# A two-layer decoder trunk: passages by token tile, a plain fp32 first feed-forward step, and split weights in units of 2048 columns

**Trace summary.** The page is one execution under the profiler, slowest core; times in us unless marked ns, Lnnn a source line. Parts: engine busy times, 40 slices in busy tenths (PEclk is TensorE's granted clock), DMA queues, the critical chain, the costliest instruction groups (busy, mean ns, idle before and its releaser), DMA issues.

```text
span 1560.0 us, 20189 instructions
## 1 busy us (share of the span) xinstructions
PE 1494.3 (96%) x7163; PEld 1208.3 (77%) x7163; DVE 1273.0 (82%) x1438; ACT 959.0 (61%) x1100; POOL 3.9 (0%) x48
## 2 busy tenths in 40 slices
PE   6999899999999999999999999999999999999894
PEld 5775699996875788888878878878878888887683
DVE  4656887774454799999999999999989999989997
ACT  1123444442121588787788778878778878877673
POOL 0000000000000000000000000000000000000000
PEclk9999999999999899999999999999999999999998
DMA  9994379876473299899989989989989999998960
GB/s 352 395 338 157 135 270 320 310 276 255 179 277 109 70 372 369 322 352 374 350 326 373 372 300 371 373 305 371 369 307 365 372 335 343 368 371 301 329 231 29
DMA packets 200574, 471.66 MB, mean 302 GB/s; under 512 B 6608, under 2 KB 31294, under 8 KB 200522
## 3 DMA queue, kind: packets, MB, share of 16 engines
q1 hardware_dynamic: 197824, 466.64, 81.8%
q10 hardware_dynamic: 2698, 4.33, 0.8%
HBM read 469.91 MB, written 1.05 MB: 302 GB/s over the span
## 4 chain that ended last, share of the span: by engine, by line
PE 90%; DVE 5%; ACT 2%; issue 1%; DMA 1%; SPq 0%; DVEq 0%; ACTq 0%
PE ps L1485 23%; PE ps L1486 23%; PE ps L1487 23%; PE ps L1354 5%; PE ps L1438 2%; PE ps L1574 2%; PE ps L1479 2%; PE ps L1344 2%; PE ps L1605 2%; DVE low L1071 1%; DMA raw<-in_w_ada_dram 1%; PE ps L1649 1%; PE ps L1299 1%; PE ps L1286 0%; PE ps L1654 0%
## 5 line engine op out<-in xcount | busy, mean ns | idle before, releaser
L1071 DVE TENSOR_TENSOR low<-raw,w_hi 128x1024 fp32r<-128x1024 f32 x672 | 791.1, 1221 | 45.5 <-ACT w_hi L687 29.0
L687 ACT ACTIVATE w_hi<-raw 128x1024 fp32r<-128x1024 f32 x672 | 703.4, 1061 | 157.5 <-PE ps L1487 152.1
L1485 PE MATMUL ps<-w_hi,h_lo 128*128 128x512 f32 x896 | 356.8, 398 | 4.4 <-DVE low L1071 2.9
L1486 PE MATMUL ps<-low,h_hi 128*128 128x512 f32 x896 | 351.8, 393 | 0.0
L1487 PE MATMUL ps<-w_hi,h_hi 128*128 128x512 f32 x896 | 349.2, 390 | 0.0
L1485 PE MATMUL ps<-w_hi,hid_lo 128*128 128x512 f32 x536 | 210.5, 393 | 4.7 <-DVE low L1071 1.6
L1486 PE MATMUL ps<-low,hid_hi 128*128 128x512 f32 x536 | 210.2, 392 | 0.0
L1487 PE MATMUL ps<-w_hi,hid_hi 128*128 128x512 f32 x536 | 208.7, 389 | 0.0
L1485 PEld LDWEIGHTS ps<-w_hi,h_lo 128*128 128x128 f32 x896 | 168.4, 188 | 47.6 <-DVE low L1071 8.5
L1487 PEld LDWEIGHTS ps<-w_hi,h_hi 128*128 128x128 f32 x896 | 168.2, 188 | 37.8
L1486 PEld LDWEIGHTS ps<-low,h_hi 128*128 128x128 f32 x896 | 168.4, 188 | 33.6
(11 more groups left out here) (287 smaller groups left out, 1295.5 us busy)
## 6 DMA issues: line engine op xcount, KB each, us to landing
raw<-in_moe_w_gate_dram SPq DMA_DIRECT2D x56, 2048.0 KB, 7.8
raw<-in_moe_w_up_dram SPq DMA_DIRECT2D x56, 2048.0 KB, 7.9
raw<-in_moe_w_down_dram SPq DMA_DIRECT2D x56, 2048.0 KB, 7.7
raw<-in_w_ada_dram SPq DMA_DIRECT2D x20, 2048.0 KB, 10.9
raw<-in_w_in_dram SPq DMA_DIRECT2D x6, 2048.0 KB, 17.2
raw<-in_ffn_w_gate_dram SPq DMA_DIRECT2D x11, 1024.0 KB, 9.3
raw<-in_ffn_w_up_dram SPq DMA_DIRECT2D x11, 1024.0 KB, 11.6
raw<-in_ffn_w_down_dram SPq DMA_DIRECT2D x11, 1024.0 KB, 11.2
```

The lines of the kernel that those rows point to most:

```text
L687: act.activation(w_hi[:, (FF_UNITS + k) % SRING, :], raw[moe_slot(m)][:, (k % 4) * UNIT:(k % 4 + 1) * UNIT], ACT.Copy).then_inc(unit_hi, 1)
L1071: dve.tensor_tensor(low[moe_slot(m)][:, part], raw[moe_slot(m)][:, part], w_hi[:, q, :].bitcast(F32), ALU.subtract).then_inc(unit_lo, 1)
L1485: pe.matmul(o, x_lo, hi, start=first, stop=False, skip_group_check=True)
L1486: pe.matmul(o, x_hi, lo, start=False, stop=False, skip_group_check=True)
```

**Old kernel.**

| what | us |
|---|---|
| time, median of 3 runs | 1567.15 (1565.25 to 1567.71) |
| profiled execution, time | 1562.09 |
| its span | 1560.0 |
| TensorE busy | 1494.3 (96%) |
| VectorE busy | 1273.0 (82%) |
| ScalarE busy | 959.0 (61%) |
| mean granted TensorE clock, as a share | 0.985 |

**Task.**

```python
for l in range(DEPTH):
    mod = (c_act @ w_ada[l] + b_ada[l])[:, None, :]
    shift1, scale1, gate1, shift2, scale2, gate2 = jnp.split(mod, 6, axis=-1)
    h = x * (1 + scale1) + shift1
    y = hybrid_mixer(h, cos, sin, w_in[l], ..., w_o[l])      # attention and short convolution
    x = layer_norm(DEEPNORM_ALPHA * x + gate1 * y, ln1_g[l], ln1_b[l])
    h = x * (1 + scale2) + shift2
    if l % 2 == 0:   # (silu(h @ wg) * (h @ wu)) @ wd, 2816 hidden columns
        f = swiglu(h, ffn_w_gate[i], ffn_w_up[i], ffn_w_down[i])
    else:            # 8 experts of 3584 hidden columns, two chosen per token
        f = top2_moe(h, moe_router_w[i], moe_router_b[i], moe_w_gate[i], moe_w_up[i], moe_w_down[i])
    x = layer_norm(DEEPNORM_ALPHA * x + gate2 * f, ln2_g[l], ln2_b[l])
```

**Patch.** A unit is now 2048 columns, the ring of hi parts has three, and what follows certain units is renumbered. The first feed-forward step multiplies plain fp32, tile by tile. Layer norm, transposes and modulation go tile by tile, and the layer norm half by half of the columns; the output projection and the last down projection signal each half. The scatter of an expert item moves behind the first unit of the next. VectorE's residual and fold work of the last item moves ahead of the items and behind the last unit. There are fewer or other filler matmuls, the load of x comes after two more weight loads, and one row of the first modulation product is summed on VectorE instead of TensorE. `moe_acc` is cleared by GpSimd.

```diff
-UNIT = 1024
-SRING = 4
-HEAD = 4
+UNIT = 2048
+SRING = 3
+HEAD = 3
-FF_UNITS = 6 * FF_STEPS
-E_UNITS = 12 * E_STEPS
+FF_UNITS = 3 * (FF_STEPS - 1) + 1
+E_UNITS = 6 * E_STEPS
...
+PE_ROWS = (1, 2, 3)
...
 def moe_first_unit(j):
-    return 0 if j == 0 else 8 + 12 * (j - 1)
+    return 0 if j == 0 else 4 + 6 * (j - 1)
...
+        HT, HT2 = (0, 8, 20, 32), (0, 8, 12, 16)
+        XT_BANK = ((0, 2), (2, 5), (0, 2), (0, 2))
+        ACT_C, DVE_C = (0, 1, 2, 3), (4, 5, 6, 7)
+        def chunk_ready(v, t, c):
+            if v >= 1 and t == 0:
+                return ht_ready, HT[v] + c + 1
+            if c in ACT_C:
+                return ht_ready, HT[v] + (8 if v else 4 * t) + ACT_C.index(c) + 1
+            return ht2_ready, HT2[v] + (0 if v else 4 * t) + DVE_C.index(c) + 1
...
-                if name == ("ada", 0, 1):
+                if name == ("ada", 0, 3):
                     for t in range(TT):
                         sp.dma_start(x_sb[:, t, :], a["x"][0, t * P:(t + 1) * P, :]).then_inc(x_loaded, 16)
...
 # ScalarE: modulation of one tile
+                tok = slice(t * P, (t + 1) * P)
+                for c in range(KC) if v >= 1 and t == 0 else ACT_C:
+                    act.wait_ge(xt_mm, TT * KC * v + KC * t + (c | 3) + 1)
+                    act.activation(h_t[:, c, tok], ps[:, XT_BANK[v][t] + c // 4, (c % 4) * P:(c % 4 + 1) * P], ACT.Identity,
+                                   scale=scale[:, c:c + 1], bias=shift[:, c:c + 1]).then_inc(ht_ready, 1)
...
 # VectorE
+            def layer_norm(k, t, gated):
+                for half in range(2):
+                    cols = slice(half * 512, (half + 1) * 512)
+                    gated(t, half, cols)
+                    ins = dve.bn_stats(stats[:, t, half, :], yv[:, t, cols])
+                link(ins)
+                dve.bn_aggr(meanvar[:, t, :], stats[:, t, :, :]).then_inc(var_ready, 1)
...
                 fold(2 * l + 1)
-                layer_norm(2 * l, gated)
+                behind(0)
+                layer_norm(2 * l, 0, gated)
+                normalise(2 * l, 0)
+                behind(1)
+                layer_norm(2 * l, 1, gated)
+                normalise(2 * l, 1)
+                modulate(2 * l + 1, l, 2, None, 1)
...
+            def head_lo(t):
+                moe_lo(0, t)
+            mixer(1, head_lo)
...
-            for k in range(HEAD):
-                moe_lo(0, k)
+            moe_lo(0, 2)
+            dve.wait_ge(bank7_free, len(BANK7))
+            residual(2, 0)
             dve.wait_ge(logit_mm, 1)
...
-                if head and not tail:
-                    after[28], after[32] = [("residual", 0)], [("residual", 1)]
-                    after[40], after[44] = [("fold", 0)], [("fold", 1)]
                 for j in range(E_STEPS):
-                    after.setdefault(moe_first_unit(j) + 9, []).append(("hid", j))
-                    after.setdefault(moe_first_unit(j + 1) + 6 if j < E_STEPS - 1 else E_UNITS - 2, []).append(("hidt", j))
+                    after.setdefault(moe_first_unit(j) + 4, []).append(("hid", j))
+                    after.setdefault(moe_first_unit(j + 1) + 3 if j < E_STEPS - 1 else E_UNITS - 2, []).append(("hidt", j))
...
-                            dve.wait_ge(unit_used, i * E_UNITS + (FF_UNITS + moe_first_unit(j) + 8))
+                            dve.wait_ge(unit_used, i * E_UNITS + (FF_UNITS + moe_first_unit(j) + 4))
                             hidden(i * E_STEPS + (FF_STEPS + j))
...
+                elif head:
+                    for t in range(TT):
+                        link(dve.tensor_tensor(moe_acc[:, t, :], moe_acc[:, t, :], gate2[:, :], ALU.mult))
+                        link(dve.tensor_tensor(x_res[:, t, :], x_res[:, t, :], moe_acc[:, t, :], ALU.add))
...
+            residual(2, 1)
             with dve.Fori(0, E - 1) as i:
...
 # TensorE
                 if l >= 1:
-                    warm(11, 2, 1)
-                    turn_input(2 * l)
+                    warm(2, 2, 1)
+                    turn_input(2, 0)
...
+                            if t == 1 and half == 1 and c == 2:
+                                turn_input(2 * l + 1, 0)
                             m = pe.matmul(ps[:, (0, 5)[t] + half, :], a_t[:, c, t * P:(t + 1) * P],
                                           oa[:, c, half * 512:(half + 1) * 512], start=(c == 0), stop=(c == 3))
-                    m.then_inc(ya_mm, 1)
+                        m.then_inc(ya_mm, 1)
...
-            warm(6, 4, 0)
-            turn_input(1)
-            warm(3, 4, 0)
+            def ff_first(t, what):
+                w = slot_of(("gu", 0))[:, what * 2048:(what + 1) * 2048].rearrange("p (c n) -> p c n", c=KC)
+                for f in range(2):
+                    for c in range(KC):
+                        pe.wait_ge(*chunk_ready(1, t, c))
+                        m = pe.matmul(ps[:, what, f * T + t * P:f * T + (t + 1) * P], w[:, c, f * P:(f + 1) * P],
+                                      h_t[:, c, t * P:(t + 1) * P], start=(c == 0), stop=(c == KC - 1))
+                return m
...
+                if s == 0:
+                    wait_load(pe, ("gu", 0))
+                    ff_first(0, 0)
+                    ff_first(0, 1)
+                    turn_input(1, 1)
+                    ff_first(1, 0)
+                    ff_first(1, 1).then_inc(ff0_mm, 1)
...
-            warm(6, 4, 1)
-            turn_input(3)
...
+                if t == 1:
+                    warm(3, 0, 1)
+                    turn_input(3, 1)
...
-                    for k in range(4):
-                        hi, lo = unit(moe_first_unit(j) + 4 * what + k)
-                        for c in range(2):
+                    for k in range(2):
+                        hi, lo = unit(moe_first_unit(j) + 2 * what + k)
+                        for c in range(4):
...
+                        if prior and j == 0 and what == 0 and k == 0:
+                            scatter(i - 1)
```

More of the change, by code:

```diff
@@ L374, in trunk, with side @@
                 e_loads.append(("d", j - 1))
+        HT, HT2 = (0, 8, 20, 32), (0, 8, 12, 16)
[7 more added lines that the diff above has]
+            return ht2_ready, HT2[v] + (0 if v else 4 * t) + DVE_C.index(c) + 1
+        def side(h, b):
+            return h[:, 4 * b:4 * b + 4, P:T]
         def bank7(use):
@@ L494, in drain_ada, with modulate @@
                     ada_init(k + 2)
-            def modulate(v, l, row, last):
+            def modulate(v, l, row, last, t):
                 if v == 0:
@@ L503, in modulate, with layer_std @@
                     shift, scale = modf[:, v, 0, :], modf[:, v, 1, :]
[L504 to L516, removed]
+                tok = slice(t * P, (t + 1) * P)
[3 more added lines that the diff above has]
+                                   scale=scale[:, c:c + 1], bias=shift[:, c:c + 1]).then_inc(ht_ready, 1)
+            def layer_std(k, t):
+                act.wait_ge(var_ready, TT * k + t + 1)
+                act.activation(std[:, t:t + 1], meanvar[:, t, 1:2], ACT.Sqrt, bias=eps[:, 1:2]).then_inc(std_ready, 1)
             def ln_rows(k):
@@ L546, in mixer @@
             def mixer(l):
-                modulate(2 * l, l, 0, ("ada", l, 1, 0))
+                if l == 0:
+                    modulate(0, 0, 0, ("ada", 0, 1, 0), 0)
+                    modulate(0, 0, 0, ("ada", 0, 1, 0), 1)
+                else:
+                    layer_std(1, 0)
+                    modulate(2, 1, 0, None, 0)
+                    layer_std(1, 1)
+                    modulate(2, 1, 0, None, 1)
                 if l == 0:
@@ L658, in _ @@
                 if s < FF_STEPS:
-                    for k in range(1 if s == 0 else 0, 4):
-                        ff_unit(("gu", s), k * UNIT, u + k)
-                        if s >= 1 and k == 2:
+                    for k in range(2):
+                        if s >= 2:
+                            ff_unit(("gu", s), k * UNIT, u + k)
+                        if s >= 1 and k == 1:
                             ff_hid(s - 1)
@@ L664, in _ @@
                         drain_ff_ada(s - 1)
-                    u += 4
+                    u += 2
                 if s >= 1:
-                    for k in range(2):
-                        ff_unit(("dn", s - 1), k * UNIT, u + k)
+                    ff_unit(("dn", s - 1), 0, u)
                 if s == FF_STEPS:
@@ L710, in item @@
                 if head and not tail:
[L711 removed]
+                    after[10] = [("rows", 3)]
                 for j in range(E_STEPS):
[L713 to L714 removed]
+                    after.setdefault(moe_first_unit(j) + 3, []).insert(0, ("silu", j))
+                    after.setdefault(moe_first_unit(j + 1) + 3 if j < E_STEPS - 1 else E_UNITS - 2, []).append(("hidt", j))
                 if not head:
@@ L800, in modulate @@
                     shift, scale = modf[:, v, 0, :], modf[:, v, 1, :]
[L801 to L814, removed]
+                tok = slice(t * P, (t + 1) * P)
+                for c in DVE_C:
```

(167 more changed lines are left out.)

140 lines of the change are left out of this document (64 added, 76 removed).

**After the run.** New time over old: 1.0075, so slower.

The changed kernel takes 1577.08 us (median of 5 runs, 1573.26 to 1579.88), the kernel before 1565.25 beside it (five runs, among them the three of before): ratio 1.0075, 95% interval 1.0051 to 1.0100. It is 0.75% slower; 1553 was forecast.

A forecast was written before the change was run, and what follows sets the result against it. TensorE was taken to set the pace across most of the span, with gains only where it idles or waits for VectorE. Gains of 32 us less 18 of waits gave 14 faster: 1553 us, range 1536 to 1567.

The forecast's parts named there:

- The ring of three in place of four: Expert items, rival tested in the experiments: three hi parts make ScalarE copy too late, TensorE waits on slots; no chance given.
- This term: Expert steps: TensorE waits for VectorE's coarse unit, 0.3 to 0.4 us with refilling, 56 times, about 18 us.
- The gains: Where TensorE idles or waits for VectorE, in passages, last item, scatter and start: 32 us saved in all.
- The strongest way to the other side: Expert-step waits of 0.6 us (34 us) and gains of 25, time about 1576; slower at all: chance 0.13.
- Its clock: Less warmed passages: the clock falls, so that they give 25 us instead of 32.
- 1 + 8 + 6 + 6 = 21 us: Gains up to the first expert product: start, first feed-forward step, passage into second mixer, second mixer to first expert.
- The start: Start of the kernel: a gain of about 1 us.
- The first feed-forward step and both passages around the dense part: First mixer's output projection to feed-forward step 0, about 8 us; passage into the second mixer, about 6.
- The passage into the experts: From the second mixer to the first expert, 40.9 us with TensorE busy 36.5: about 6 us gained.
- Moving the scatter: Expert items: the scatter behind a unit saves up to 0.7 us per item, about 5 in all.
- The last item's work: Last item's first stretch, 5.0 us of TensorE idle: residual and fold work moves away, about 6 us with what follows.

**Why the prediction failed.**

**The main cause of the slower time.** Behind each up projection VectorE must wait for TensorE, do the hidden product (0.69 us) and then subtract a whole unit of 2048 columns (2.29 us) before it signals. TensorE has one finished unit meanwhile, about 2.8 us. In a full expert item of the trace TensorE stood 4.0 us in eight waits for lower halves, six of them at this place (every step but the first), and lost 0.27 more after each; items went from 125.8 to 130.9 us. With each unit's subtraction made and signalled in two halves, and nothing else changed, items took 125.40 us and the kernel 1537.38 us against 1577.08; with the hidden product moved one unit later in VectorE's list, 126.52 and 1545.35; with the hidden product done twice, 135.15 and 1613.82. The ring of three in place of four is not that cause: it was the same in all three. Only one wait of 0.36 us per item begins at ScalarE, whose copy there stands behind a table load and the silu; with the halves it was gone too, and a fourth slot was not tried.

**The mechanism was foreseen, its price not.** The prediction said that TensorE would wait about 0.3 us once per expert step, 0.3 to 0.4 with refilling, 18 us in 56 steps, and set that against 32 us of gain. This term is the step that failed: it measured 41.9 us, by the profiled spans of the changed kernel (1575.0) and of the one that signals by halves (1533.1). The gains, which that kernel has without the waits, came to 26.9 (from 1560.0), 5 fewer than forecast. 26.9 less 41.9 is the 15.0 that was lost. Three things were missing in the term:

- The idle time of 0.3 was right (0.32 in the trace), but the refilling was put at 0 to 0.1. The first product after a wait took 0.50 us in the chain instead of 0.23; the load of its weights had waited with it: 0.59 per wait, not 0.35.
- Two larger waits per item, and the one that begins at ScalarE, were not looked for. In step 1 the renumbering of the list put the next item's selection (0.72 us) directly between the hidden product and the subtraction, where the old list had it one unit earlier: 1.05 idle. At the seam the next item's inputs are modulated and split ahead of its first unit, as they were before with half the subtraction and no wait: 0.99 idle.
- Counted in the trace, all eight come to 4.0 idle + 8 x 0.27 = 6.2 us per item, about 49 in eight items. The halves gave back 41.9; where the other 7 lie was not found.

The strongest way to the other side had named waits of 0.6 (34 us) and gains of 25 us because the clock would fall, together 1576 us, within a chance of 0.13 for any slowdown. Its price per wait was right. Its clock did not come: the granted clock was 0.82 in the last passage, from the second mixer's end to the first expert product, against 0.83 before, and 1.00 in the two passages around the dense part, as before. So its nearness to the measured 1577.08 is in part luck.

**The passages came near their sum.** 1 + 8 + 6 + 6 = 21 us were forecast up to the first expert product; 20.1 came in this profile. The two kernels in which the hidden product was later or done twice, with the same lists up to there, reached it 3.8 and 3.5 us later, so the gain is known only to about 4 us. The start gave 2.3 instead of 1. The first feed-forward step and both passages around the dense part gave 13.5 of 14. The passage into the experts gave 3.7 of 6: VectorE now makes one lower half and two operations of the residual ahead of the router's numbers, and copies these 3.4 us after TensorE's last product for them (at 495.53 us); before, it copied them within 0.1 us. TensorE idles 2.8 us there, where before filler matmuls covered the wait for the chosen experts.

**The items' own gains.** Moving the scatter took its wait of 0.7 us away; in the kernel that signals by halves an item is 0.4 us shorter than before. The last item's work was moved as forecast. From the last item's modulated inputs to the end the kernel by halves took 150.6 us against 156.7 before, 6.1 less where 6 were forecast; the changed kernel took 155.2, because the last item has the new waits too.

**What the coarse unit bought.** VectorE was busy 4.5 us less per item and ScalarE 7.5 us less (100.42 to 92.93). With the subtractions back at 1024 columns VectorE was busy 113.02 us, so about half of its 4.5 belongs to their length. Neither engine was the limit: an item came out longer with less work on both. In the Trainium skill the page "VectorE: DVE Perf Modes", section "The TRN2 errata — SBUF-src ops pay a fixed extra latency per instruction", gives (N + 151)/0.96 ns for an fp32 tensor_tensor add; the trace's subtractions agree, 2287 ns beside 2291 for 2048 columns and 1221 beside 1224 for 1024. The page "Advanced Engine Details and Errata", section "TRN2 Errata", advises large tiles of 512 or 1024 elements against the gap between instructions. Here two subtractions of 1024 in a row took 2.36 us against 2.29 for one of 2048, so the gap saved is 0.07 us of VectorE's time per unit, off the path, while the later signal cost TensorE 0.59 per step.

**What to carry to other kernels.**

When a unit of work doubles, look not at the busy time that it saves but at each place where its producer first waits for its consumer: from there, the work up to the next signal must fit in what the consumer still has in hand. An engine that is busy 85% of a stretch has no room at such a place; adding 0.61 us there added 0.61 to every step. Load and signal need not have one size: with coarse copies and buffers and a signal per half this kernel took 1537.38 us, against 1561.89 before the change. And where a fixed list is renumbered in coarser units, look for entries that fall together: here two that had a unit between them ended up side by side.

**What the runs showed of the hardware.**

- A wait of TensorE of 0.32 us cost about 0.59: the product after it stood 0.50 us in the chain instead of 0.23. The row of its weight load shows it starting with the product, after the same signal (0.75 us idle). In the Trainium skill the page "TensorE: Matmul & The Clock Gate", section "Step-by-step: what each phase is for", has weight loads pulled ahead of running matmuls; the trace shows that within a unit (the next load starts at 704.70, with the product of 704.59 still running), and not across this wait.
- On VectorE operations in a row overlap a little: hidden product and subtraction began 0.61 us apart (701.65 to 702.26), though the first is listed with 0.69, and eight subtractions of 1024 columns took 9.17 us in a row, 1.15 each, where one is listed with 1.22.
